# Both stick-breaking layers: tokens turned unscaled, their scale applied after the projections

**Profiler page.** One profiled execution on the slowest core, in us unless ns is written; L12 is line 12 of the kernel. 1 busy time (PEld: TensorE's weight loads), 2 busy tenths in 40 slices (PEclk: granted clock), 3 DMA queues, 4 the chain that ended last, 5 costly groups with the idle time before them and its releaser, 6 DMA issues.

```text
span 1660.7 us, 28692 instructions
## 1 busy us (share of the span) xinstructions
PE 1626.6 (98%) x12208; PEld 1496.4 (90%) x12208; DVE 1193.2 (72%) x1675; ACT 926.2 (56%) x1265; POOL 340.1 (20%) x376
## 2 busy tenths in 40 slices
PE   8999999999999998999999999999999999999999
PEld 7979999898999987899998988999988898899998
DVE  5677679766786679878777676887786766665555
ACT  5665554545557768465555665555554755543444
POOL 1432799601380010000000133110007200000000
PEclk9999999999999999999999999999999999999999
DMA  7445557564556554546554534656555632555551
GB/s 247 157 147 172 181 175 244 175 201 145 194 172 203 181 182 148 179 153 203 193 188 134 171 127 154 204 177 204 177 177 155 201 105 95 168 195 178 187 192 53
DMA packets 203391, 286.12 MB, mean 172 GB/s; under 512 B 6432, under 2 KB 162272, under 8 KB 203264
## 3 DMA queue, kind: packets, MB, share of 16 engines
q1 hardware_dynamic: 197584, 272.25, 49.5%
q0 software_dynamic: 2224, 5.75, 1.4%
q10 hardware_dynamic: 3456, 6.29, 1.1%
HBM read 279.03 MB, written 5.24 MB: 171 GB/s over the span
## 4 chain that ended last, share of the span: by engine, by line
PE 85%; DVE 9%; ACT 4%; issue 1%; POOL 1%; DMA 0%; SPq 0%; DVEq 0%; ACTq 0%
PE ps L107 83%; DVE wlo L119 3%; DVE arena L119 2%; PE ps L110 2%; ACT arena L113 2%; ACT whi L113 1%; DVE ol L119 1%; DVE xres L119 1%; DVE arena L125 1%; DVE arena L122 0%; POOL sm L119 0%; DVE arena L137 0%; DVE xl L125 0%; ACT oh L113 0%; POOL arena L146 0%
## 5 line engine op out<-in xcount | busy, mean ns | idle before, releaser
L119 DVE TENSOR_TENSOR wlo<-raw,whi 128x2048 fp32r<-128x2048 f32 (+2 forms) x259 | 602.9, 2334 | 204.8 <-ACT whi L113 204.7
L107 PE MATMUL ps<-xh,whi 128*128 128x256 f32 x2296 | 655.1, 285 | 2.3 <-DVE wlo L119 1.7
L107 PE MATMUL ps<-xh,wlo 128*128 128x256 f32 x2296 | 649.5, 283 | 0.0
L107 PE MATMUL ps<-xl,whi 128*128 128x256 f32 x2296 | 649.4, 283 | 0.0
L113 ACT ACTIVATE whi<-raw 128x2048 fp32r<-128x2048 f32 (+2 forms) x259 | 490.9, 1899 | 205.8 <-PE ps L107 201.8
L107 PEld LDWEIGHTS ps<-xh,whi 128*128 128x128 f32 x2296 | 439.3, 191 | 10.0 <-issue 4.1
L107 PEld LDWEIGHTS ps<-xl,whi 128*128 128x128 f32 x2296 | 439.5, 191 | 2.0 <-issue 0.2
L107 PEld LDWEIGHTS ps<-xh,wlo 128*128 128x128 f32 x2296 | 439.4, 191 | 0.1
L107 PE MATMUL ps<-whi,oh 128*128 128x512 f32 (+1 forms) x640 | 249.3, 390 | 3.7 <-DVE ol L119 2.3
L107 PE MATMUL ps<-wlo,oh 128*128 128x512 f32 (+1 forms) x640 | 247.1, 386 | 0.0
L107 PE MATMUL ps<-whi,ol 128*128 128x512 f32 (+1 forms) x640 | 246.5, 385 | 0.0
(11 more groups left out here) (168 smaller groups left out, 1769.7 us busy)
## 6 DMA issues: line engine op xcount, KB each, us to landing
raw<-in_ffn_w_up SPq DMA_DIRECT2D x88, 1024.0 KB, 5.1
raw<-in_ffn_w_down SPq DMA_DIRECT2D x44, 1024.0 KB, 5.0
raw<-in_sb_w_qkv SPq DMA_DIRECT2D x23, 1024.0 KB, 6.8
raw<-in_w_ffn_in SPq DMA_DIRECT2D x22, 1024.0 KB, 5.0
raw<-in_w_in SPq DMA_DIRECT2D x19, 1024.0 KB, 5.2
raw<-in_w_ffn_out SPq DMA_DIRECT2D x11, 1024.0 KB, 4.8
raw<-in_sb_w_o SPq DMA_DIRECT2D x8, 1024.0 KB, 4.9
raw<-in_sg_w_in SPq DMA_DIRECT2D x8, 1024.0 KB, 5.2
```

The costliest lines, as they stand in the source:

```text
L107: return NOP if self.e is None else self.e.matmul(*a, **k)
L119: return NOP if self.e is None else self.e.tensor_tensor(*a, **k)
```

**Timings so far.**

| | us |
|---|---|
| median of three runs | 1661.81 |
| profiled execution | 1662.43 |
| its span on the core | 1660.7 |
| TensorE busy | 1626.6 (98%) |
| VectorE busy | 1193.2 (72%) |
| ScalarE busy | 926.2 (56%) |
| GpSimd busy | 340.1 (20%) |

**Reference program.**

```
def rmsnorm(x, g):
    y = xf * lax.rsqrt(jnp.mean(xf * xf, axis=-1, keepdims=True) + EPS) * g

def stick_breaking_attention(xn, w_qkv, w_o):
    qkv = (xn @ w_qkv).reshape(B, L, 3, SB_HEADS, SB_HEAD_DIM)
    q = qkv[:, :, 0] * (SB_HEAD_DIM ** -0.5);  k = qkv[:, :, 1];  v = qkv[:, :, 2]
    z = einsum('bthd,bshd->bhts', q, k)
    mask = s_pos < t_pos
    log_1m = where(mask, log_sigmoid(-z), 0.0)
    log_w = log_sigmoid(z) + cumsum(log_1m, reverse=True) - log_1m
    w = where(mask, exp(log_w), 0.0)
    o = einsum('bhts,bshd->bthd', w, v)
    return o @ w_o
...
    for i in range(DEPTH):          # DEPTH = 4; mixers: stick, gating, s5, stick
        x = x + mixer_i(rmsnorm(x, norm_g[i, 0]))
        x = x + conv_gated_ffn(rmsnorm(x, norm_g[i, 1]), ...)
```

**Modification.** Both stick layers take the raw form. What moves:

- `RAW` gets "stick0" and "stick1"; the tokens are turned unscaled. For stick1 this happens within the last tile of ffn2 and the first of stick1, as it already does from stick1 to ffn3. For stick0 SP loads the gains ahead of the tokens, and TensorE turns each quarter of the tokens when it lands.
- For stick0 VectorE, not ScalarE, makes the high part of the first half weight tile (`first_half_dve`); ScalarE squares the second half of the tokens behind its high parts.
- `raw_scale_pe` stands right behind qk(0,0), and v(0,0) waits until ScalarE has copied r (`r_out`).
- Queries and keys leave PSUM by VectorE, multiplied by r (`scaled`); ScalarE no longer has these eight 128x512 copies per layer, and gets one 128x256 copy of r. Values leave by the same two engines as before, multiplied by r as a scalar of the token.

The diff at its core:

```
@@ loads of the gains, tables, turning
-        (gains: last of the six loads)
+        pst = self.ar[:, 0:P]
+        sp.dma_start(pst[0:64, :], self.A["norm_g"]...).then_inc(*self.up("gains_in", by=16))
         xin = self.A["x"].rearrange("b (t p) d -> p (b t) d", p=P)
...
-    RAW = {"ffn2": 40, "ffn3": 56, "ffn4": 72, "ple": 80}
-    RAW_AFTER = {"stick1": "ffn3", "second": "ffn4", "ffn4": "ple"}
-    RAW_BANKS = {"ffn2": (4, 5, 6, 7), "ple": (4, 6, 5, 7)}
+    RAW = {"stick0": 0, "ffn2": 40, "stick1": 48, "ffn3": 56, "ffn4": 72, "ple": 80}
+    RAW_AFTER = {"ffn2": "stick1", "stick1": "ffn3", "second": "ffn4", "ffn4": "ple"}
+    RAW_BANKS = {"stick0": (1, 2, 3, 7), "stick1": (0, 1, 2, 3), "ffn2": (4, 5, 6, 7), "ple": (4, 6, 5, 7)}
@@ first weight tile
+    def first_half_dve(self, dv):
+        raw, hi, lo = (w[0][:, 0:1024] for w in (self.raw, self.whi, self.wlo))
+        dv.wait_ge(*self.on("raw_first"))
+        dv.tensor_copy(hi, raw).then_inc(*self.up("hi_first"))
+        dv.wait_ge(*self.on("hi_first"))
+        dv.tensor_tensor(lo, raw, hi.bitcast(F32), ALU.subtract).then_inc(*self.up("lo_first"))
@@ raw_act
+        if st == "stick0":
+            squares(0, 0)
+            squares(1, 0)
+            ac.wait_ge(*self.on("gains"))
+            self.raw_high_act(ac, st, 0)
+            self.raw_high_act(ac, st, 1)
+            self.cut_hi(ac, ("qk", st, 0, 0), 0)
+            squares(0, 1)
+            squares(1, 1)
+            return
@@ stick_pe
             if s == c == 0:
+                if st == "stick1":
+                    self.raw_turn_pe(pe, st, 0, 1)
                 ins = self.feat_major_pair(pe, w, self.qk_bank(0, 0), st)
...
             ins.then_inc(*self.up("tile", "qk", st, s, c))
+            if s == c == 0:
+                self.raw_scale_pe(pe, st)
         def vals(blk, s):
             w = self.tile(pe, "v", st, blk, s)
+            if blk == s == 0:
+                pe.wait_ge(*self.on("r_out", st))
@@ stick_act
-        def qk(s, c):
-            self.cut_hi(ac, ("qk", st, s, c))
-            ac.wait_ge(*self.on("tile", "qk", st, s, c))
-            ... two activations out of PSUM, queries with scale=0.125
...
-                    ac.activation(v[:, 0, blk * 512:(blk + 1) * 512], B[6][:, :], ACT_F.Copy)...
+                    ac.wait_ge(*self.on("r_col", st))
+                    ac.activation(v[:, 0, blk * 512:(blk + 1) * 512], B[6][:, :], ACT_F.Copy, scale=r32[:, 0:1])...
-        qk(0, 0)
-        qk(0, 1)
+        self.cut_hi(ac, ("qk", st, 0, 0))
+        self.raw_scale_act(ac, st)
+        self.cut_hi(ac, ("qk", st, 0, 1))
@@ stick_dve
+        def scaled(s, c):
+            bank = self.qk_bank(s, c)[:, :].rearrange("p (a b) -> p a b", b=256)
+            dv.wait_ge(*self.on("tile", "qk", st, s, c))
+            dv.wait_ge(*self.on("r_out", st))
+            if c == 0:
+                dv.scalar_tensor_tensor(qT[:, 2 * s:2 * s + 2, :], bank, SCALE, r, ALU.mult, ALU.mult)...
+            else:
+                dv.tensor_tensor(kT[:, 2 * s:2 * s + 2, :], bank, r, ALU.mult)...
         def fill(what, *key):
...
+                if what == "qk":
+                    scaled(*key)
                 self.cut_lo(dv, (what, st) + key)
...
+        self.cut_lo(dv, ("qk", st, 0, 1), 0)
+        self.raw_sums_dve(dv, st)
         self.cut_lo(dv, ("qk", st, 0, 0))
+        self.raw_diag_dve(dv, st)
+        dv.tensor_scalar(rs[:, 4:6], rs[:, 0:2], 32.0, None, ALU.mult).then_inc(*self.up("r_col", st))
+        scaled(0, 0)
         self.cut_lo(dv, ("qk", st, 0, 1))
+        scaled(0, 1)
@@ scalar, vector, tensor
-        self.norm_act(ac, "stick0", 0, more=lambda: self.cut_hi(ac, ("qk", "stick0", 0, 0), 0))
+        self.raw_act(ac, "stick0")
...
-        self.norm_pe(pe, "stick0")
+        self.gains_pe(pe)
+        for j in range(2):
+            for t in range(2):
+                self.raw_turn_pe(pe, "stick0", t, j)
...
-        self.norm_pe(pe, "stick1")
```

More of the change, by code:

```diff
@@ L336, in cut_lo @@
             if i == 0:
-                dv.wait_ge(*self.on("hi_first"))
-                dv.tensor_tensor(self.wlo[0][:, 0:1024], self.raw[0][:, 0:1024], self.whi[0][:, 0:1024].bitcast(F32),
-                                 ALU.subtract).then_inc(*self.up("lo_first"))
                 s = slice(1024, 2048)
@@ L371, in feat_major_pair @@
         for k in range(KT):
-            if st in self.RAW and k == 2:
+            if st in self.RAW and st != "stick0" and k == 2:
                 self.raw_turn_pe(pe, st, 1, 1)
@@ L528, in raw_turn_pe @@
     def raw_turn_pe(self, pe, st, t, j):
-        pe.wait_ge(*self.on("x_new", st, t, j))
+        self.wait_x(pe, st, t, j)
         for kt in range(4 * j, 4 * j + 4):
@@ L551, in raw_act @@
         ss = self.small("ss" + st, 5)
-        ac.wait_ge(*self.on("gains2" if self.RAW[st] >= 64 else "gains"))
         def squares(t, j):
             c = slice(j * 512, (j + 1) * 512)
-            ac.wait_ge(*self.on("x_new", st, t, j))
+            self.wait_x(ac, st, t, j)
             ac.activation(self.jk[:, t, c], self.x[:, t, c], ACT_F.Square, accum_out=ss[:, 2 * t + j:2 * t + j + 1]).then_inc(*self.up("squared", st, t, j))
+        if st == "stick0":
[8 more added lines that the diff above has]
+            return
+        ac.wait_ge(*self.on("gains2" if self.RAW[st] >= 64 else "gains"))
         self.raw_high_act(ac, st, 0)
@@ L574, in raw_diag_dve @@
         rs, dg = self.small("rs" + st, 6), self.diag(st)
+        if st == "stick0":
+            dv.wait_ge(*self.on("const", "ident"))
         for t in range(2):
@@ L581, in raw_scale_pe, with raw_scale_bank, raw_scale, raw_scale_act @@
             pe.wait_ge(*self.on("scaled", st, t))
-            ins = pe.matmul(self.B[3][:, t * P:(t + 1) * P], self.nones[:, :], self.diag(st)[:, t, :], start=True, stop=True)
+            ins = pe.matmul(self.raw_scale_bank(st)[:, t * P:(t + 1) * P], self.nones[:, :], self.diag(st)[:, t, :], start=True, stop=True)
         ins.then_inc(*self.up("r_turned", st))
-    def raw_scale(self):
-        return self.ar[:, 5120:5376]
+    def raw_scale_bank(self, st):
+        return self.B[6 if st[0:5] == "stick" else 3]
+    def raw_scale(self, st):
+        return self.ar[:, 9984:10240] if st[0:5] == "stick" else self.ar[:, 5120:5376]
+    def raw_scale_act(self, ac, st):
+        ac.wait_ge(*self.on("r_turned", st))
+        ac.activation(self.raw_scale(st), self.raw_scale_bank(st)[:, 0:256], ACT_F.Copy).then_inc(*self.up("r_out", st))
     NORM_BANKS = {"stick0": (4, 5, 0, 1, 2, 3, 6, 7), "stick1": (4, 5, 0, 1, 2, 3, 6, 7), "s5": (4, 5, 0, 1, 2, 3, 6, 7),
@@ L980, in stick_act @@
         B = self.B
-        def qk(s, c):
-            self.cut_hi(ac, ("qk", st, s, c))
-            ac.wait_ge(*self.on("tile", "qk", st, s, c))
-            bv = self.qk_bank(s, c)[:, :].rearrange("p (a b) -> p a b", b=256)
-            if c == 0:
-                ac.activation(qT[:, 2 * s:2 * s + 2, :], bv, ACT_F.Copy, scale=0.125).then_inc(*self.up("qk_out", st, s, c))
-            else:
-                ac.activation(kT[:, 2 * s:2 * s + 2, :], bv, ACT_F.Copy).then_inc(*self.up("qk_out", st, s, c))
+        r32 = self.small("rs" + st, 6)[:, 4:6]
         def fill(what, *key):
@@ L994, in fill @@
             elif what == "qk":
-                qk(*key)
+                self.cut_hi(ac, ("qk", st) + key)
             else:
@@ L3043, in scalar @@
         ac.preload_act_table_set("natural_log_exp_and_others")
-        self.norm_act(ac, "stick1", 48)
+        self.raw_act(ac, "stick1")
         self.stick_act(ac, "stick1")
@@ L3055, in vector @@
         self.lo_done = 0
-        self.rstd(dv, "stick0", 0)
         self.gains_dve(dv)
-        self.rstd(dv, "stick0", 1)
+        self.raw_low_dve(dv, "stick0", 0)
+        self.first_half_dve(dv)
+        self.raw_low_dve(dv, "stick0", 1)
         self.cut_lo(dv, ("qk", "stick0", 0, 0), 0)
-        self.turned_dve(dv, "stick0", 0)
         self.stick_dve(dv, "stick0", "ffn0", self.early_dve(dv))
@@ L3070, in vector @@
         self.ffn_dve(dv, 2, "stick1")
-        self.turned_dve(dv, "stick1", 48)
         self.stick_dve(dv, "stick1", "ffn3")
```

20 lines of the change are left out of this document (10 added, 10 removed).

**Effect.** The kernel needs nearly the same time, 0.38% more.

The changed kernel takes 1667.97 us as a median of six executions (1666.22 to 1668.89), against 1661.41 for the kernel before on the same chip: a ratio of 1.0038, 95% interval 1.0028 to 1.0048, so 6.6 us slower. In a later comparison it was 1666.97 against 1662.16 (1.0033, interval 1.002 to 1.0045). The forecast of 1666.0 is low by 1 to 2 and inside its range. That it is so close owes something to luck: the sum of 3.55 was laid on the profiled execution of 1662.43, which stands 1.0 above the median of 1661.41. As a change, 3.55 was forecast and 6.6 and 4.8 were measured.

What follows compares the result with a forecast made beforehand. TensorE, busy in 98% of the span, was taken to bound the kernel. Terms of 2.6 + 1.25 - 0.3 = 3.55 us on the profiled 1662.43 gave 1666.0, with a range from 1662.5 to 1669.0.

Steps and rivals of the forecast that it cites:

- Term 2: Start of stick1: TensorE waits for the diagonals behind the first tile, so the second tile ends later, +1.25 us.
- The clock: Rival: TensorE's clock falls to half speed in the new waits, likelier in stick1 than stick0; +2.6 us, chance 0.25.
- A granted clock of 0.50 behind the waits: Sign of a wrong forecast: TensorE at 1.2 GHz behind the idle times at the nones matmuls in stick0 and stick1.
- Term 1: Start of stick0: the second tile waits for the diagonals behind the third tile's cut, losing the head start; +2.6 us.
- Term 3: Loops of both stick layers: eight copies per layer move to VectorE at no cost, and -0.3 us once.
- The wait of 0.80: Step 4 of stick1: TensorE's wait for ScalarE's copy of the keys, foretold to be gone.
- another length of a step: Sign of a wrong forecast: a step of the loop has another length than before.
- ScalarE's relief per step: Rival: the copy ScalarE loses shortens steps 2 to 5 of both layers, -3.8 us, giving 1662.4; chance 0.16 including cancelling waits.
- Copies that do not fit: Rival: VectorE's copies delay its weight cut by up to 0.7 in steps 2 to 5 of both layers; 1671, chance 0.05.
- The change without stalls: Rival: third tile's cut not ahead of the diagonals, stick0 2 earlier and stick1 2.9, 1657.5; faster after all: chance 0.04.

Runs made afterwards that it cites:

- e2: The changed kernel with 26 unread matmuls added in TensorE's wait in stick1; 1666.34 us against 1661.79 for the kernel before (1.0027).
- e7: The changed kernel with each of the six scaled copies of stick1's loop made twice by VectorE; 1668.67 us (1.0037 against the kernel before).
- e3: The kernel before with the change in stick0 alone; 1664.14 us against 1661.79 for the kernel before (1.0016).
- e8: The changed kernel run again without any edit; 1666.97 us against 1662.16 for the kernel before (1.0033).
- e9: The changed kernel with 12 unread matmuls added in TensorE's wait in stick1; 1667.28 us against 1661.74 for the kernel before (1.0034).
- e5: The changed kernel with the nones matmuls moved into the second tile in both stick layers; 1660.15 us against 1662.16 before (0.9987).
- e4: The kernel before with the change in stick1 alone; 1665.24 us, ratio 1.0019 against the kernel before.

**Why the prediction came out as it did.**

**Term 2, stick1, +1.25: right.** The first tile ended 9.09 behind the transposes (9.1 in the prediction), the wait was 3.41 (3.4), and with the clock held the layer loses 1.30 (e2).

**The clock: the step that failed.** The sum had it at nothing; it stood among the rivals with a chance of 0.25, and that rival happened beside the forecast's own terms. In stick1 the clock fell in all five profiles with 1.97 or more of waiting. It cost 203.19 - 201.70 = 1.49, and 2.2 in the one (e7) where it stayed low twice as long. A granted clock of 0.50 behind the waits was one of the prediction's own signs of being wrong, and the windows show it. So the time is right by two errors that partly cancel: the clock left out, and a base 1.0 above the median.

The rival's price was too high for stick1. I had 2.6, from the spell of s5, which I read as ending at 661.6; a granted clock of 0.61 in the half microsecond from 661.50 puts its end at 661.9, 5.5 behind the wait. A spell in stick1 lasts 3.4, and with starts 0.213 apart instead of 0.120, 1.5 of it is lost. I held stick1 for the likelier place, which was right; in stick0 it fell in two of six profiles with the same start.

**Term 1, stick0, +2.6: right in place, not settled in size.** All stations came in the order foretold: first product 11.77 (12.4; VectorE's high part took 0.68, not 1.1), the diagonals behind the third cut, a wait of 1.73 (about 2), the matmuls of the first tile at the lower level until 15.3. The third tile, for which I had 28.6, began at 28.34 to 28.48 in three of the profiles with this start (e2, e3, e8), at 27.57 in e9, and at 29.19 and 29.95 in the two where the clock fell. In the profiled execution the transfers were 0.7 earlier than I had read, so the cut ended at 20.84, not 21.6; in e2 and e3 it ended at 21.60 and 21.47. The first of the two power operations ran in its short form (0.56), as I had supposed, and the second diagonal ended 0.74 behind the cut (0.78). Six profiles with this start read their first scores at 30.01 to 32.38 (mean 31.1), two with the old one at 28.48 and 27.30: 3.2 more, and 2.7 where the clock held. By time, the layer alone costs 2.35 (1.2 to 4.2 by its interval).

**Term 3, -0.3: wrong, no gain shows.** The wait of 0.80 is gone: the waits of TensorE between 920 and 1000, before and after, are

```profile
PE ps L107 <- ACT arena L113: 0.8, 1, 0.8
PE ps L107 <- DVE arena L137: 0.5, 1, 0.5
```

```profile
PE ps L107 <- DVE ol L119: 0.5, 1, 0.5
PE ps L107 <- DVE arena L122: 0.5, 1, 0.5
```

But another wait, for the low part of an output, has come, and the loop is as long as before (78.10 for 78.13). From step 5's scores (976.01) to the long piece of TensorE's work at the loop's end (994.12) it is 18.11 before and 18.08 after. Whether the new wait is what took up the gain was not tried. Scaling the values is not quite free either: VectorE's operation on 128x512 takes 0.75 where its plain copy took 0.69. That step 0 would run 0.85 late and step 1 take it up was right to 0.01. The prediction contradicts itself here, since it also calls another length of a step a sign of being wrong.

**The rivals that fell.** ScalarE's relief per step: steps 2 to 4 kept their length, step 5 gave 0.1. Copies that do not fit: e7 doubled them in steps 2 to 5 without effect. Its price was also added wrongly: 5.6 on top of the first two terms is 1671.9, not 1671. The change without stalls, 1657.5: excluded as argued, but e5 shows that this was a matter of where the `nones` matmuls stand. Even so 2.0 are won, not the 4.9 of that rival, since stick0 gains nothing that shows. One more slip: with the first power operation short, the diagonals of stick0 end at 22.4 and term 1 is 2.40, not 2.35.

**The sum.** 1.3 and 1.5 in stick1, 2.4 to 3.2 in stick0 with its occasional clock, 0 for the loop: 5.2 to 6.0, where 4.8 and 6.6 were measured. The forecast's 3.55 lacked the clock. Open is why the clock falls near 1404 (1400 in e4) in two of the twelve profiles. Both have a fall in stick1, but three others (e7, e8, e9) have one too and none there. It was not tried apart.

**What to carry to other kernels.**

A matmul that folds a late statistic into the result belongs as far back in TensorE's queue as its first reader allows. In stick1, behind the first tile it cost 3.4 of idle time, in the middle of the second none. Price a wait of TensorE in a dense stretch as the wait plus what a fall of the clock behind it costs in rows of the same kernel, and ask whether useful work can stand in it: with the clock, half of what stick1 lost was no wait at all.

**What the runs showed of the hardware.**

- The granted clock around a wait of TensorE: it stayed at 1.00 behind idle times of 0.30 and 1.32 (stick1), 1.26, 1.26, 1.31 and 1.42 (stick0) and 1.35 or 1.36 (near 1220, in all twelve profiles). It fell with 1.97 and 3.4 (stick1), 1.73 and 1.80 (stick0) and 2.32 (s5, every profile that has this wait). The fall came inside the wait in some profiles (655.06 in the kernel before, 914.13 in e7) and up to 1.8 behind its end in others (916.55 in the changed kernel). Behind 0.55 and 0.25 among thin matmuls it fell in two profiles of twelve.
- GpSimd's power operation on one column took 0.54 to 0.56 alone and 2.42 (stick0) or 2.65 (stick1) when it ran beside VectorE's subtraction of 128x2048 (2.28). In stick0 the one that began 0.23 ahead of the subtraction kept its 0.56. The Trainium skill's page "SBUF — State Buffer" (section "SBUF: two separate sides") says that VectorE and GpSimd share a port pair that is locked by whichever starts first. GpSimd's numbers agree. No run shows VectorE kept waiting: the subtraction that began 0.33 ahead of the end of GpSimd's operation took 2.29 all the same.
- VectorE's copy of 128x1024 in SBUF took 0.68, its subtraction of the same size 1.23, ScalarE's copy 1.06.
- The start of one and the same kernel differs between profiles by 1.2 up to its first scores, with 32 matmuls taking 6.36 in one and 5.23 in the other (the kernel before, and e4, whose stick0 is the same): as much as the smaller terms of this change.
